# First projection blocks by pass, the last output block in two token halves, and a new order of ScalarE and VectorE work around the second block's attention

### What is the reference?

```python
# first block
xn = rmsnorm(x, norm_mix_g)
p, u, v = split(xn @ w_in)                 # pool, gate and value parts; v is computed first
h = x + concat([pool_mixer(p), gelu(u) * spatial_gate(layernorm(gelu(v)))]) @ w_out
h = h + mem_cross_attention(rmsnorm(h), mem)
h = h + conv_ffn(rmsnorm(h))
x = rmsnorm(h, final_norm_g)
# second block
q, k, v, glu_a, glu_b = split(rms_norm(x, norm1_g) @ w_in2)
attn = stick_breaking_attention(rms_norm(q), rms_norm(k), v)      # 8 heads of 64
c = glu_a * sigmoid(glu_b)
c = silu(layer_norm(causal_depthwise_conv(c, 31 taps)))
x = x + concat([attn, c]) @ w_out2
gate, val = split(rms_norm(x, norm2_g) @ w_up2)
x = x + (silu(causal_depthwise_conv(gate, 3 taps)) * val) @ w_down2
```

### Which lines change?

The first four blocks go by pass: for a feature tile all four token tiles take hi by hi, then w_lo, then xg_lo, and each pass waits for its own operand. The sums of squares stand ahead of the eighth feature tile instead of behind the sixth; VectorE adds a tile's squares one tile later. The last output block is computed, added and stored in two halves of 256 tokens, in banks of their own. Seven taps move from behind the gated unit into it, and taps, weight roundings and squares stand in another order in the attention.

```diff
@@ sync
-            for m in range(DT):
+            for m in range(DT - 1):
...
-            sp.wait_ge(stored, 16 * DT)
+            for half in range(2):
+                t = slice(half * SEQ // 2, (half + 1) * SEQ // 2)
+                sp.wait_ge(banks_freed, BLOCKS + half - USE_LAG)
+                sp.dma_start(a_out[:, DT - 1, t], h[:, DT - 1, t]).then_inc(stored, 16)
+            sp.wait_ge(stored, 16 * (DT + 1))
@@ scalar, start
+            x_hi(1)
             x_square(0)
-            x_hi(1)
             x_square(1)
@@ scalar, attention
             qk_squares_of(3)
             qk_rstd_of(3)
+            weights_hi_for(QK + 2)
             s_weights(1)
-            weights_hi_for(QK + 2)
 
             table(SIGMOIDS)
             qk_squares_of(4)
             s_parts_of(2)
             s_parts_of(3)
+
             table(LOGS)
-            weights_hi_for(QK + 3)
             qk_rstd_of(4)
             qk_squares_of(5)
-            weights_hi_for(QK + 4)
+            weights_hi_for(QK + 3)
             s_weights(2)
             qk_rstd_of(5)
             s_weights(3)
             pair_values_hi(0)
+            weights_hi_for(QK + 4)
 
             table(SIGMOIDS)
+            weights_hi_for(QK + 5)
             s_parts_of(4)
             s_parts_of(5)
+            qk_squares_of(6)
+
             table(LOGS)
-            weights_hi_for(QK + 5)
-            qk_squares_of(6)
             weights_hi_for(QK + 6)
             weights_hi_for(QK + 7)
             qk_squares_of(7)
             qk_rstd_of(6)
+            s_weights(4)
             qk_rstd_of(7)
-            s_weights(4)
             s_weights(5)
...
             s_weights(6)
-            ln_squares(0, 2)
+            ln_squares(0, 1)
             s_weights(7)
-            ln_squares(2, 2)
+            ln_squares(1, 1)
+            ln_squares(2, 1)
+            ln_squares(3, 1)
@@ vector, start
-                add_squares_in_bank(SQ0[NORM_MIX] + m, X_SUM_BANK, 1, m)
+                else:
+                    add_squares_in_bank(SQ0[NORM_MIX] + m - 1, X_SUM_BANK, 1, m - 1)
+            add_squares_in_bank(SQ0[NORM_MIX] + DT - 1, X_SUM_BANK, 1, DT - 1)
             variance(NORM_MIX, D)
@@ vector, gated unit
-                conv_taps((0, 4, 5, 5)[i])
+                conv_taps((0, 4, 7, 7)[i])
                 dve.wait_ge(blocks_done, GLU + 2 * i + 2)
                 dve.wait_ge(glu_gate, i + 1)
                 nc.vector.tensor_tensor(conv_in[:, i, :], ps[:, bank, :], k2[:, i, :], ALU.mult).then_inc(banks_freed, 1)
-                conv_taps((3, 5, 5, 42)[i])
+                conv_taps((3, 6, 7, 41)[i])
@@ vector, attention
             s_scan(1)
-            conv_taps(5)
+            conv_taps(4)
             qk_apply(3)
             conv_taps(1)
             qk_input(4)
+            conv_taps(2)
             value_steps()
-            conv_taps(3)
-
             s_scan(2)
             qk_input(5)
             s_scan(3)
             qk_apply(4)
-            conv_taps(1)
             qk_apply(5)
-            conv_taps(3)
+            conv_taps(4)
             pair_values_lo(0)
-            conv_taps(11)
+            conv_taps(8)
             qk_input(6)
-
             s_scan(4)
             qk_input(7)
             s_scan(5)
             qk_apply(6)
+            conv_taps(1)
             qk_apply(7)
@@ vector, end
+            for half in range(2):
+                t = slice(half * SEQ // 2, (half + 1) * SEQ // 2)
+                dve.wait_ge(blocks_done, BLOCKS + half)
+                nc.vector.tensor_tensor(h[:, DT - 1, t], ps[:, LAST_BANKS[half], t], h[:, DT - 1, t], ALU.add).then_inc(banks_freed, 1)
@@ tensor, start
+            def first_tokens_part(b):
+
+                for kk in range(2):
+                    k = 2 * b + kk
+                    c = slice(kk * SEQ, (kk + 1) * SEQ)
+                    if k == DT - 1:
+                        square_sums(SQ0[NORM_MIX] + 8, which=(1,))
+                    if b == 0 and kk == 0:
+                        pe.wait_ge(first_hi, 1)
+                    else:
+                        pe.wait_ge(w_hi_ready, b + 1)
+                    pe.wait_ge(tile_hi, TILE0[NORM_MIX] + k + 1)
+                    for t in range(ST):
+                        pe.matmul(ps[:, t, :], xg_hi[:, k, t * P:(t + 1) * P], w_hi[:, b, c], start=k == 0, stop=False)
+                    pe.wait_ge((w_lo_half, w_lo_ready)[kk], b + 1)
+                    for t in range(ST):
+                        pe.matmul(ps[:, t, :], xg_hi[:, k, t * P:(t + 1) * P], w_lo[:, b, c], start=False, stop=False)
+                    pe.wait_ge(*tile_ready(NORM_MIX)(k))
+                    for t in range(ST):
+                        mm = pe.matmul(ps[:, t, :], xg_lo[:, k, t * P:(t + 1) * P], w_hi[:, b, c], start=False, stop=k == DT - 1)
+                mm.then_inc(blocks_done, 1)
...
             for part in range(4):
-                tokens_part(INV[part], part, xg, ST, 0)
-                if part == 2:
-                    square_sums(SQ0[NORM_MIX] + 8, which=(1,))
+                first_tokens_part(part)
@@ tensor, end
+            def last_output(n):
+
+                b, s = BLOCKS - 1, (BLOCKS - 1) % RING
+                pe.wait_ge(w_lo_ready, b + 1)
+                pe.wait_ge(banks_freed, b - USE_LAG + 1 - RING)
+                for half in range(2):
+                    t = slice(half * SEQ // 2, (half + 1) * SEQ // 2)
+                    for k in range(n):
+                        c = slice(k * P, (k + 1) * P)
+                        mm = three(ps[:, LAST_BANKS[half], t], (w_hi[:, s, c], w_lo[:, s, c]), (y_hi[:, k, t], y_lo[:, k, t]), k == 0, k == n - 1)
+                    mm.then_inc(blocks_done, 1)
```

More of the change, by code:

```diff
@@ L313, in build @@
         LN_BANK = 6
+        LAST_BANKS = (3, 7)
         OUT2_FIRST_BANK = 7
@@ L1362, in tokens_part @@
                     pe.wait_ge((w_lo_half, w_lo_ready)[kk], b + 1)
-                    if b < RING:
-                        pe.wait_ge(*tile_ready(NORM_MIX)(k))
                     c = slice(kk * SEQ, (kk + 1) * SEQ)
@@ L1591, in ffn @@
                         features(down + s, down + s - USE_LAG, s, yy, kt=n)
-                    with pe.Fori(1, DT // RING) as i:
-                        for s in range(RING):
-                            features(i * RING + (down + s), i * RING + (down + s - USE_LAG), s, yy, kt=n)
+                    if down + DT < BLOCKS:
+                        with pe.Fori(1, DT // RING) as i:
+                            for s in range(RING):
+                                features(i * RING + (down + s), i * RING + (down + s - USE_LAG), s, yy, kt=n)
+                    else:
+                        for s in range(RING - 1):
+                            features(down + RING + s, down + RING + s - USE_LAG, s, yy, kt=n)
+                        last_output(n)
             ffn(FFN1, NORM_FFN, Y_F1, WO)
```

### What did one profiled run look like?

How to read it: one execution, slowest core, us unless ns; L and a number is a source line. 1 busy time by engine, 2 the same in 40 slices (tenths; PEclk the granted TensorE clock), 3 DMA queues, 4 the chain that set the end, 5 groups by cost and what they waited for, 6 DMA issues and landing times.

```text
span 1208.9 us, 16388 instructions
## 1 busy us (share of the span) xinstructions
PE 1201.3 (99%) x5558; PEld 989.1 (82%) x5558; DVE 600.6 (50%) x883; ACT 509.3 (42%) x679; POOL 587.0 (49%) x472
## 2 busy tenths in 40 slices
PE   9999999999999999999999999999999999999998
PEld 7988888888888888888888887768888888888887
DVE  6882446433654155613564899974343124321431
ACT  7532554444443134422465337876433223331331
POOL 5886553233554534453466752415445544454444
PEclk9999999999999999999999999999999999999999
DMA  8343322112322322232223331203233323323222
GB/s 304 127 144 131 115 95 88 53 60 80 103 89 89 127 81 89 102 122 70 87 88 123 105 111 50 84 18 105 88 104 104 100 75 104 104 88 104 83 78 83
DMA packets 34224, 119.46 MB, mean 99 GB/s; under 512 B 4095, under 2 KB 4223, under 8 KB 33919
## 3 DMA queue, kind: packets, MB, share of 16 engines
q1 hardware_dynamic: 33886, 118.53, 29.0%
q10 hardware_dynamic: 288, 0.24, 0.1%
HBM read 115.61 MB, written 2.10 MB: 97 GB/s over the span
## 4 chain that ended last, share of the span: by engine, by line
PE 96%; ACT 2%; DVE 1%; issue 0%; DMA 0%; SPq 0%; ACTq 0%; DVEq 0%
PE ps L1329 30%; PE ps L1331 30%; PE ps L1330 30%; PE ps L1640 1%; PE ps L1657 1%; PE ps L1387 1%; PE ps L1386 1%; PE ps L1385 1%; PE ps L1687 1%; ACT ps L707 0%; PE ps L1612 0%; PE ps L1395 0%; PE ps L1470 0%; DMA h<-x_t 0%; PE ps L1461 0%
## 5 line engine op out<-in xcount | busy, mean ns | idle before, releaser
L384 POOL TENSOR_TENSOR w_lo<-w_raw,w_hi 128x512 fp32r<-128x512 f32 x430 | 557.7, 1321 | 593.4 <-ACT w_hi L493 355.8
L1329 PE MATMUL ps<-xg_hi,w_hi 128*128 128x512 f32 x960 | 376.5, 392 | 0.3 <-DVE slab L1217 0.3
L1331 PE MATMUL ps<-xg_hi,w_lo 128*128 128x512 f32 x960 | 373.7, 389 | 0.0
L1330 PE MATMUL ps<-xg_lo,w_hi 128*128 128x512 f32 x960 | 373.7, 389 | 0.0
L1329 PE MATMUL ps<-y_hi,w_hi 128*128 128x512 f32 (+1 forms) x608 | 231.1, 380 | 0.2 <-DVE y_lo L858 0.2
L1331 PE MATMUL ps<-y_hi,w_lo 128*128 128x512 f32 (+1 forms) x608 | 229.8, 378 | 0.0
L1330 PE MATMUL ps<-y_lo,w_hi 128*128 128x512 f32 (+1 forms) x608 | 229.8, 378 | 0.0
L1329 PEld LDWEIGHTS ps<-xg_hi,w_hi 128*128 128x128 f32 x960 | 180.2, 188 | 38.1 <-issue 1.0
L1330 PEld LDWEIGHTS ps<-xg_lo,w_hi 128*128 128x128 f32 x960 | 180.3, 188 | 37.9 <-issue 1.0
L1331 PEld LDWEIGHTS ps<-xg_hi,w_lo 128*128 128x128 f32 x960 | 180.2, 188 | 37.8
L493 ACT ACTIVATE w_hi<-w_raw 128x1024 fp32r<-128x1024 f32 x124 | 130.5, 1053 | 126.0 <-PE ps L1331 126.0
(11 more groups left out here) (220 smaller groups left out, 1050.5 us busy)
## 6 DMA issues: line engine op xcount, KB each, us to landing
w_raw<-weights SPq DMA_DIRECT2D x199, 512.0 KB, 3.2
w_raw<-weights SPq DMA_DIRECT2D x16, 384.0 KB, 3.0
out_t<-h SPq DMA_DIRECT2D x8, 256.0 KB, 2.0
h<-x_t SPq DMA_DIRECT2D x3, 512.0 KB, 9.0
slab<-mem_t SPq DMA_DIRECT2D x2, 512.0 KB, 10.9
slab<-mats_in SPq DMA_DIRECT2D x1, 1024.0 KB, 5.4
y_free<-slab SPq DMA_DIRECT2D x1, 896.0 KB, 5.3
w_raw<-weights SPq DMA_DIRECT2D x2, 256.0 KB, 3.9
```

The costliest lines, as they stand in the source:

```text
L384: nc.gpsimd.tensor_tensor(w_lo[:, s, half], w_raw[:, s, half], w_hi[:, s, half].bitcast(F32), ALU.subtract).then_inc(done, 1)
L1329: pe.matmul(out, w[0], x[0], start=first, stop=False)
L1330: pe.matmul(out, w[0], x[1], start=False, stop=False)
L1331: return pe.matmul(out, w[1], x[0], start=False, stop=last)
```

### How fast was the old version?

| | |
|---|---|
| time, median of 3 runs | 1210.72 us (1210.51 to 1210.91) |
| time of the profiled execution | 1210.65 us |
| its span | 1208.9 us |
| TensorE (PE) busy | 1201.3 us, 99% of the span |
| VectorE, ScalarE, GpSimd busy | 50%, 42%, 49% |
| granted TensorE clock | 1.0 in the whole span |
| chain that ended last | PE 96%, ScalarE 2%, VectorE 1% |
| a 512-column matmul to the next (timeline) | 0.227 us |
| a 256-column matmul to the next (timeline) | 0.12 us |
| rounding of a weight block on ScalarE (L481, mean) | 1.06 us |

### What was predicted before the run?

The prediction took TensorE, busy 1201.3 of 1208.9 us, to bound the kernel. Start 0.6, attention with taps 1.0 and end 0.2 us summed to 1.8 us won, so 1208.9 us, between 1207.6 and 1210.8.

### Did it help?

The kernel needs nearly the same time, 0.26% more.

| | before | after |
|---|---|---|
| time, median of 12 runs | 1210.47 us | 1213.64 us (1213.16 to 1214.20) |
| ratio to before, 95% interval | | 1.0026 (1.0018 to 1.0034) |
| span of the profiled execution | 1208.9 us | 1211.7 us |
| TensorE busy | 1201.3 us | 1202.6 us |
| VectorE busy | 600.6 us | 609.3 us |

The kernel is slower, by 3.2 us. VectorE does one instruction more than before (884 against 883) and is busy 8.7 us longer, so nearly the same instructions take longer. The chain that ended last, on the page after, shows where: VectorE's share has gone from 1% to 6%, and L1211, the line of a tap, is in it.

A forecast was written before the change was run, and what follows sets the result against it.

The forecast's parts named there:

- The taps, counted as 0.1 us won: Attention stage: seven taps leave where VectorE has little slack; no listed TensorE wait is for a tap, so 0.1 us.
- The attention's wait of 1.0 us, counted as some 0.9 us won: Attention: the 1.06 us weight conversion on ScalarE moves behind the squares, so most of TensorE's 1.0 us wait should go.
- The start, counted as 0.6 us won: First blocks: beginning with xg_hi and w_hi wins about 0.8 us; later sums of the memory's squares leave 0.6 us.
- Its first step: Kernel start: TensorE's first pass should start as the warm-up ends, without the 0.58 us wait for xg_lo.
- The end, counted as 0.2 us won: Last output block: half width saves 0.27 us and perhaps 0.2 us of the store; more matmuls take 0.24 us more.
- The rival that the prediction named: Gated unit: later value weights and seven more taps cost some 2 us, start's gain lost, 1212 us; chance of slower 0.08.

### Why was the prediction wrong?

Forecast were 1208.9 us, 1.8 us less than before, and at most 1210.8; measured are 3.2 us more than before (1213.64 against 1210.47 us). The main cause is taps of the 31-tap convolution that VectorE runs beside GpSimd. Such a tap takes 1.8 us instead of 0.74 when its sum lies in SBUF; the change put 15 of them instead of 9 into the stretch before the attention, where GpSimd subtracts weights, and five instead of two were slowed. With GpSimd's instructions in that stretch alone cut to 16 of 512 columns, and every tap in its new place, the whole change took 1211.73 us: 1.1 us above the kernel before on the same chip instead of 3.2. With GpSimd's subtractions inside the attention cut too it took 1211.21 us, 0.5 us less again, which is inside the intervals of the two. What is left, about 0.6 us, is the size of what the new first and last blocks cost alone (1211.16 us), and neither can be told from the kernel before.

**The taps, counted as 0.1 us won, were the failed step.** The argument was that VectorE has little slack in the attention and that no listed wait of TensorE names a tap. It looked at what left the attention and not at where the taps went. Two things were there to be read in the trace before. A wait names the last releaser alone: TensorE's sum for the first query block takes ScalarE's squares, those take VectorE's scaling, and that stood in VectorE's queue behind 42 taps without a pause from 693.0 to 723.0 us. The squares were done 0.5 us before TensorE took them, so there was next to no slack ahead of the attention; after the change the scaling came 2.4 us later and TensorE waited 1.5 us. And taps do not cost alike: those into PSUM took at most 0.76 us anywhere, those into SBUF up to 1.78 us in the profile before. The taps moved into the gated unit's waits were of the cheap kind and did fit there (VectorE's wait fell from 1.51 to 0.25 us); what moved up behind them, 15 taps instead of 9, was the costly kind. So 41 taps took 32.1 us where 42 had taken 30.0; with GpSimd's instructions there cut the 41 take 27.3. The number and the places of the taps by themselves are refuted as a cause by the same runs, since both were kept.

The Trainium skill bears on this: "SBUF — State Buffer", section "Who interferes with whom", says that a VectorE instruction with two SBUF inputs contends with a GpSimd instruction that reads SBUF, and one with at most one SBUF input outside the two-port modes does not. The trace agrees: 1.78 us against 0.74 us for the taps with both tensors in SBUF, and 0.73 us beside GpSimd and without it for those that read their sum from PSUM.

**The attention's wait of 1.0 us, counted as some 0.9 us won, gave nothing.** The rounding of 1.06 us did leave the path to the fifth block's squares: TensorE gained 0.6 us there. It lost the same 0.6 us a few transposes later, at the fourth head, whose sums VectorE delivers 2.4 us later than in the kernel before, as late as TensorE had been until then (its lag went from 2.3 to 1.8 and to 2.4 us). A wait that is removed is worth no more than the distance to the next release, and the prediction did not look for that one.

**The rest of ScalarE's new order was not priced at all.** With the old taps this order alone takes the kernel to 1214.45 us, against 1211.16 with the old order. There, putting back two weight roundings frees eleven taps from GpSimd (11.1 to 7.1 us) and yet gives 1214.60 us; putting back two more lines, the seventh block's squares behind the table load and the fifth head's weights behind the last norm, gives 1211.46 us. With the two roundings back, the squares in front of the table load waited 3.26 us for VectorE, and 4.2 us of work that did not need VectorE (the load and three roundings) stood behind them. Which of the two lines costs more was not tried. With the new taps, which leave eight instead of eleven in front of the seventh block's scaling, the order costs little (1213.64 against 1213.30 us with the old one): behind the first query blocks TensorE falls back by 0.7 us in the whole change and by 3.3 us with the old taps. So neither part put back alone helps much, for different reasons: with the new taps some 2 us at the first query blocks stay lost, and with the old taps and ScalarE's new order 3.3 us are lost later, most of it at the seventh and eighth blocks.

**The start, counted as 0.6 us won, won nothing.** Its first step was right: TensorE began 0.74 us earlier, the last sum for the memory ended at 34.92 us (forecast 35.05) and TensorE waited 0.18 us for it. The forecast stopped there. The same VectorE queue, 1.6 us later since the norm's sums moved behind the seventh tile, holds up ScalarE's next step (50.25 instead of 48.71 us) and the weight roundings behind it, and so GpSimd's subtractions: they end at 83.27 instead of 81.33 us. VectorE, by then 1.4 us ahead of its old times, does the last pooling window beside them, and a step on 128x16 elements with both inputs in SBUF takes 1.12 instead of 0.17 us. At 84 us TensorE waits 0.5 us for that window and is 0.17 us behind the kernel before. So the start too seems to lose to VectorE's work beside GpSimd; this is read from the trace, and no run tried it. In the traces of the other runs with this start TensorE is 0.2 to 1.3 us behind there. The new first and last blocks alone took 1211.16 us, a ratio of 1.0004 (0.9995 to 1.0013).

**The end, counted as 0.2 us won, came about as counted:** TensorE is 3.1 us behind as the last block begins and the span ends 2.8 us later, so 0.3 us are won. From the issue of the last store to the end of the span it is 2.1 instead of 2.4 us; the forecast had put that part at 0.2 us without a row for it.

The rival that the prediction named, that the later value weights and seven more taps in the gated unit make TensorE wait for about 2 us with the start's gain lost, to 1212 us, pointed the right way, and a chance of 0.08 for slower was too little. It placed the loss in the gated unit, where none arose; it came behind it.

### What carries over to other kernels?

Before moving work on an engine that nothing waits for by name, look for idle time on that engine at the place where the work will stand, and follow the wait back beyond its last releaser. Price an instruction from the rows of the place it moves to: here the same tap costs 0.74 or 1.78 us by what GpSimd does beside it. In an engine's queue, an instruction that waits for another engine is better placed behind work that need not wait for that engine, here a table load and roundings (3.1 us, measured together with one other move).

### What did the runs show of the hardware?

The slowing is mutual: GpSimd's scaling of a tile of h, 1.29 us beside taps into PSUM, took 1.74 us beside taps into SBUF, while the tap went from 0.74 to 1.78 us. VectorE's scans, with one operand in SBUF and one in PSUM, took 2.93 to 2.95 us for four in every trace, beside GpSimd and without it.
